# Turning the position bias once on the chip instead of every head's queries and probabilities, with three loop ends and a VectorE order rewritten

## The chip, the cores and the metric

The kernel runs on one core of one Trainium2 chip. The metric is device time in microseconds (us). TensorE (PE) does the matrix products, PEld is its weight load; VectorE (DVE), ScalarE (ACT) and GpSimd (POOL) do the elementwise work; SyncE (SP) issues most loads from memory, GpSimd the others. Before the change three runs took 1019.01, 1020.89 and 1020.94 us.

## The reference

A sequence of 256 tokens of width 1024 goes through two transformer layers with modulation by a condition vector, and through a third block (pooling and recurrence, MLP, gated embedding). What the change touches is the attention of the two layers, and the last chunks of three feed-forward parts:

```python
def t5_bucket(rel):                      # distance -> one of 32 buckets
    n = jnp.maximum(rel, 0)
    ...
# layer 0, per head; layer 1 does it twice per head and subtracts
s_own = jnp.einsum('bhqd,bhkd->bhqk', qb, k_own).astype(jnp.float32) + bias_own[None].astype(jnp.float32)
s_own = jnp.where(rel_own >= 0, s_own, NEG_INF)
p = jax.nn.softmax(jnp.concatenate([s_sel, s_own], axis=-1), axis=-1).astype(v.dtype)
...
a = p[:, :, 0] - lam_full * p[:, :, 1]   # layer 1
o = rms_norm(o, subln_g) * (1.0 - lambda_init)
def swiglu(h, w_in, w_out):
    g, u = jnp.split(h @ w_in, 2, axis=-1)
    return (jax.nn.silu(g) * u) @ w_out
# third block:  h = h + jnp.square(jax.nn.relu(z @ w_up[l])) @ w_down[l]
```

The bias of a score depends only on query minus key.

## The kernel before

**Slabs.** All weights stream through a ring of three buffers as slabs of 128x2048 f32 (1 MB). A slab is loaded into `raw` (SP queue, L355), rounded by ScalarE into `w_hi` (L903, `split_hi`), its rest is put by VectorE into `w_lo` (L1238, `split_lo`), and TensorE multiplies it in three products, hi by hi, lo by hi, hi by lo (L507 to L509, `three`), with 48 matmuls of 256 columns (`col_slab`, `v_slab`) or 48 of 512 columns (`row_slab`). `slab_done` counts the slabs that TensorE has finished, `slab_lo` those that VectorE has split; the load of slab n waits for `slab_lo` of slab n - 3. Each engine runs its instructions in the order in which its block is written; semaphores join the blocks.

**Start.** The modulation matrices of layer 0 (eight loads of 1 MB with rows of 4 KB, five of them into `ada_raw`, three into `raw`) are added up by VectorE (L1246, L1250; `ada_acc` counts two for each load). Then come the split of slab 0, the modulated input `h_hi`, `h_lo` (L1326, L935, L1338), and slabs 0 (queries), 1 (keys), 2 (values) of the first pair of heads. GpSimd writes the bias over all distances as one line of 384 numbers for each head, stores it to memory (L479), waits until `ada_acc` is 12 (L483), and loads it back with one shift for each partition into `bias` (128 x 8 heads x 384, L486, 1.5 MB). Then it issues the next loads of modulation matrices into `ada_raw` (L465), which wait for `ada_acc` 12, 14 and 16.

**Flip.** A load with a shift that grows with the partition gives a bias whose row p belongs to query 127 - p. So ScalarE copies the queries out of PSUM in reversed order (L1018), and the transposed probabilities in reversed order again (L992).

**A pair of heads.** TensorE: query slab, key slab, transposes of the probabilities of the pair before (`turn_probs`), scores (L694, L695), product of probabilities and values of the pair before (`attend`), value slab, and in layer 1 four transposes of the pair before (L679, `turn_heads`), which wait for `head_scaled`. VectorE's `pair` (L1486): split of slab n + 2, modulation, split of n + 3, then in layer 1 `biased` (L1413: scores plus bias into `prob`, maxima, negated maxima `maxes`) and `heads_normalised` (L1477: `hid<-ps,hrs`, which raises `head_scaled`), then the split of n + 4, then `normalised` (divides by the sums of ScalarE's exponentials, L983, L985). In layer 0 `biased` stands behind the split of n + 4.

**Ends of the feed-forward parts.** A chunk of 256 hidden columns takes two slabs in and one out (the third block: one in and one out). Hidden values are made from the in-slabs' results (L1054, L1548; third block L1822, L1170), rounded by ScalarE (L1058, L1172) and their rest taken by VectorE (L1554, L1827, which raises `hid_lo_ready`). The last two out-slabs are done together (`row_last_two`, L554): 12 matmuls of the last but one, then a wait for `hid_lo_ready` of the last chunk. In the last chunk ScalarE and VectorE do the hidden values first, and the split of slab n + 4 (third block n + 3), which belongs to the next stage, last.

## Time and profile before

| | |
|---|---|
| median of three runs | 1020.89 us |
| profiled execution, device time | 1020.94 us |
| its span | 1019.2 us |
| busy PE, PEld, DVE, ACT | 92%, 84%, 67%, 46% of the span |
| granted TensorE clock, mean | 0.971 of full speed |
| DMA | 213.00 MB, 209 GB/s over the span |

The span is the part that the profile covers, 1.7 us shorter than the device time. Busy shares are averages over stages with different limits: TensorE is nearly always busy, so what counts is each place where it waits, and each engine that is late there.

### The profile page before, as it was taken

How to read it: one execution, taken by the hardware profiler on the slowest of the kernel's cores; microseconds unless marked ns; L12 is line 12 of the kernel's file. 1: busy time of each engine (PE TensorE's matmuls, PEld its weight loads, DVE VectorE, ACT ScalarE, POOL GpSimd, SP SyncE). 2: the span in 40 equal slices, each digit the busy share in tenths (PEclk: the TensorE clock that was granted, in tenths of full speed). 3: DMA queues.
4: the chain of work that ended last, by engine and by line, in shares of the span. 5: the costliest groups of instructions: out<-in, count | busy, mean ns of one | idle time of the engine just before them, and what ended most of it. 6: DMA issues, size and time to landing. Idle time of an engine off the chain costs nothing.

```text
span 1019.2 us, 15585 instructions
## 1 busy us (share of the span) xinstructions
PE 940.8 (92%) x6301; PEld 861.1 (84%) x6301; DVE 683.6 (67%) x793; ACT 471.7 (46%) x599; POOL 37.3 (4%) x93
## 2 busy tenths in 40 slices
PE   1699998999999989999899999997997999999985
PEld 1699977999999979997789999996986999999864
DVE  5788877968767778887754444456895554555555
ACT  2254445434334345766554343434483544354553
POOL 2101100100000000000000000000000000000000
PEclk9799999999999999999999999998999999999988
DMA  8999960989779645655245556662444656665511
GB/s 336 369 329 325 342 227 36 356 296 338 272 268 364 233 151 165 207 209 170 75 165 176 196 174 214 200 217 92 143 152 139 197 175 193 181 203 187 178 69 41
DMA packets 127840, 213.00 MB, mean 209 GB/s; under 512 B 4673, under 2 KB 97970, under 8 KB 127794
## 3 DMA queue, kind: packets, MB, share of 16 engines
q1 hardware_dynamic: 116466, 168.82, 49.6%
q0 software_dynamic: 11328, 43.53, 11.6%
q8 instruction: 33, 0.54, 0.2%
q14 instruction: 13, 0.11, 0.0%
HBM read 211.28 MB, written 1.06 MB: 208 GB/s over the span
## 4 chain that ended last, share of the span: by engine, by line
PE 79%; DVE 9%; ACT 5%; DMA 4%; issue 2%; SPq 0%; DVEq 0%; ACTq 0%
PE ps L507 25%; PE ps L509 24%; PE ps L508 24%; DMA raw<-in_moba_w_qkv 3%; DVE w_lo L1238 2%; ACT w_hi L903 2%; DMA ada_raw<-in_ada_w 1%; DVE yg L1326 1%; DVE ada_sum L1250 1%; PE ps L694 1%; PE ps L580 1%; PE ps L595 1%; DVE h_lo L1338 1%; DVE yg L1333 1%; ACT h_hi L935 1%
## 5 line engine op out<-in xcount | busy, mean ns | idle before, releaser
L1238 DVE TENSOR_TENSOR w_lo<-raw,w_hi 128x2048 fp32r<-128x2048 f32 x145 | 331.8, 2290 | 202.5 <-ACT w_hi L903 202.3
L903 ACT ACTIVATE w_hi<-raw 128x2048 fp32r<-128x2048 f32 x145 | 276.7, 1910 | 245.3 <-PE ps L509 227.2
L507 PE MATMUL ps<-h_hi,w_hi 128*128 128x256 f32 x1312 | 376.9, 287 | 11.5 <-DVE h_lo L1338 9.7
L508 PE MATMUL ps<-h_lo,w_hi 128*128 128x256 f32 x1312 | 374.5, 285 | 0.0
L509 PE MATMUL ps<-h_hi,w_lo 128*128 128x256 f32 x1312 | 374.3, 285 | 0.0
L507 PEld LDWEIGHTS ps<-h_hi,w_hi 128*128 128x128 f32 x1312 | 255.2, 194 | 15.3 <-issue 11.4
L508 PEld LDWEIGHTS ps<-h_lo,w_hi 128*128 128x128 f32 x1312 | 255.2, 194 | 1.2
L509 PEld LDWEIGHTS ps<-h_hi,w_lo 128*128 128x128 f32 x1312 | 255.1, 194 | 0.0
L507 PE MATMUL ps<-w_hi,o_hi 128*128 128x512 f32 x264 | 106.0, 402 | 4.7 <-issue 1.7
L509 PE MATMUL ps<-w_hi,o_lo 128*128 128x512 f32 x264 | 103.5, 392 | 0.0
L508 PE MATMUL ps<-w_lo,o_hi 128*128 128x512 f32 x264 | 103.5, 392 | 0.0
L1250 DVE SCALAR_TENSOR_TENSOR ada_sum<-ada_raw,c_act,ada_sum 128x1024 f32<-128x1024 f32 x51 | 65.4, 1282 | 4.4 <-DMA ada_raw<-in_ada_w 3.2
L507 PEld LDWEIGHTS ps<-w_hi,o_hi 128*128 128x128 f32 x264 | 50.1, 190 | 15.5 <-issue 3.8
L509 PEld LDWEIGHTS ps<-w_hi,o_lo 128*128 128x128 f32 x264 | 49.8, 189 | 10.9
L508 PEld LDWEIGHTS ps<-w_lo,o_hi 128*128 128x128 f32 x264 | 50.1, 190 | 9.1
L507 PE MATMUL ps<-w_hi,hid_hi 128*128 128x512 f32 x144 | 57.1, 397 | 0.1
L507 PE MATMUL ps<-w_hi,h_hi 128*128 128x256 f32 (+1 forms) x160 | 50.9, 318 | 6.4 <-DVE w_lo L1238 5.4
L508 PE MATMUL ps<-w_lo,hid_hi 128*128 128x512 f32 x144 | 56.2, 390 | 0.0
L509 PE MATMUL ps<-w_hi,hid_lo 128*128 128x512 f32 x144 | 56.0, 389 | 0.0
L508 PE MATMUL ps<-w_lo,h_hi 128*128 128x256 f32 (+1 forms) x160 | 49.8, 311 | 0.0
L509 PE MATMUL ps<-w_hi,h_lo 128*128 128x256 f32 (+1 forms) x160 | 49.6, 310 | 0.0
L1054 ACT ACTIVATE silu_g<-ps 128x512 f32<-128x512 f32 x22 | 13.1, 596 | 78.3 <-PE ps L509 78.3
(241 smaller groups left out, 964.5 us busy)
## 6 DMA issues: line engine op xcount, KB each, us to landing
raw<-in_ffn_w_in SPq DMA_DIRECT2D x44, 1024.0 KB, 5.2
ada_raw<-in_ada_w POOLq DMA_DIRECT2D x40, 1024.0 KB, 7.5
raw<-in_ffn_w_out SPq DMA_DIRECT2D x22, 1024.0 KB, 5.0
raw<-in_w_up SPq DMA_DIRECT2D x16, 1024.0 KB, 5.7
raw<-in_w_down SPq DMA_DIRECT2D x16, 1024.0 KB, 4.9
raw<-in_moba_w_qkv SPq DMA_DIRECT2D x12, 1024.0 KB, 8.5
raw<-in_diff_w_qkv SPq DMA_DIRECT2D x12, 1024.0 KB, 5.2
raw<-in_w_in SPq DMA_DIRECT2D x6, 1024.0 KB, 5.1
```

What stands on the lines that cost most here:

```text
L507: T.matmul(out_ap, hi_s, hi_m, start=start, stop=False, skip_group_check=True)
L508: T.matmul(out_ap, hi_s, lo_m, start=False, stop=False, skip_group_check=True)
L509: return T.matmul(out_ap, lo_s, hi_m, start=False, stop=stop, skip_group_check=True)
L580: last = T.matmul(ps[:, banks[c]], ones[:], ada_sum[:, slot, half(c)], start=True, stop=True)
L595: last = T.matmul(ps[:, TURN[z][2 * t + c], f * P:(f + 1) * P], xt[:, t, fs], diag[:, t], start=True, stop=True)
L694: T.matmul(late, q[rs, hh, P:S], k[rs, hh, :], start=True, stop=True)
L903: A.activation(w_hi[:, n.place], raw[:, n.place], ACT.Copy).then_inc(slab_hi, 1)
L935: A.activation(h_part(h_hi, t, c), turned_tile(t, c), ACT.Copy).then_inc(hi_ready, 1)
L1054: A.activation(silu_g[:], ps[:, n.place], ACT.Silu).then_inc(silu_ready, 1)
L1238: V.tensor_tensor(w_lo[:, n.place], raw[:, n.place], w_hi[:, n.place].bitcast(F32), ALU.subtract).then_inc(slab_lo, 1)
L1250: V.scalar_tensor_tensor(out=ada_sum[:, slot], in0=buffer[:, k], scalar=scalars[k], in1=ada_sum[:, slot], op0=ALU.mult, op1=ALU.add)\
L1326: last = V.tensor_scalar(turned_tile(t, c)[:, f], ps[:, TURN[z][2 * t + c], f * P:(f + 1) * P], gains[:, k:k + 1], mods[:, shift, k:k + 1] ...
```

## The change

- GpSimd builds `flip`, a matrix with ones on the other diagonal. The wait for `ada_acc` ahead of the bias load is gone.
- TensorE multiplies `flip` with the loaded bias in six blocks of 128x512 (f32): three ahead of slab 0, three between the key slab and the first scores. ScalarE copies each result back over `bias`. The key slab waits for the first three copies; the first scores and the first `biased` wait for all six.
- ScalarE's copies of queries and of transposed probabilities are plain. The early load of the Exp table (L975) is gone; a load stands ahead of the first exponential instead.
- In layer 1 VectorE splits slab n + 4 ahead of `biased` and `heads_normalised`.
- The last chunks of the three feed-forward parts are no longer written apart: the split of the next stage's slab stands ahead of the last hidden values' rounding and rest, as in all other chunks.

```diff
@@ gpsimd
+            G.memset(flip[:], 0.0).then_inc(ident_step, 1)
+            pool.wait_ge(ident_step, 3)
+            G.affine_select(out=flip[:], in_=flip[:], compare_op=ALU.not_equal, fill=1.0, base=1 - P,
+                            pattern=[[1, P]], channel_multiplier=1).then_inc(ident_step, 1)
...
-            pool.wait_ge(ada_acc, 2 * 6)
             for first, at, width in ((0, 0, S), (P, S, P)):
@@ tensor
+            pe.wait_ge(ident_step, 4)
+            pe.wait_ge(bias_loaded, 32)
             pe.wait_ge(mod_ready, 2)
+            def flip_bias(blocks):
+                for b in blocks:
+                    T.matmul(ps[:, FLIP_BANKS[b]], flip[:], bias_flat[:, b * 512:(b + 1) * 512], start=True,
+                             stop=True).then_inc(bias_turned, 1)
             pe.wait_ge(tab_ready, 2)
+            flip_bias(range(3))
...
                     col_slab(n, 2 * l if first else None)
+                    if l == 0 and first:
+                        pe.wait_ge(bias_ready, 3)
                     col_slab(n + 1)
...
+                    elif l == 0:
+                        flip_bias(range(3, 6))
+                        pe.wait_ge(bias_ready, 6)
                     scores(pairs * 3 + 2)
@@ scalar
-            A.preload_act_table(ACT.Exp)
+            def bias_out(blocks):
+                for b in blocks:
+                    act.wait_ge(bias_turned, b + 1)
+                    A.activation(bias_flat[:, b * 512:(b + 1) * 512], ps[:, FLIP_BANKS[b]], ACT.Copy)\
+                        .then_inc(bias_ready, 1)
+            bias_out(range(3))
...
-                    A.activation(qkv[:, 0].rearrange("p h (t s) -> p (h t) s", t=ST),
-                                 ps[:, n.place].rearrange("p (u s) -> p u s", u=2 * ST)[:, :, ::-1], ACT.Copy,
-                                 scale=(HALF if l else HD) ** -0.5).then_inc(qkv_out, 1)
+                    A.activation(qkv[:, 0], ps[:, n.place], ACT.Copy, scale=(HALF if l else HD) ** -0.5)\
+                        .then_inc(qkv_out, 1)
                     split_hi(n + 3)
                     act.wait_ge(slab_done, n.plus(2))
                     A.activation(qkv[:, 1], ps[:, (n + 1).place], ACT.Copy).then_inc(qkv_out, 1)
+                    if l == 0 and first:
+                        bias_out(range(3, 6))
...
-                        if chunk == FF_CHUNKS - 1:
-                            hidden_hi(base + chunk + 1, chunk % 2)
-                            split_hi(n + 4)
-                            continue
@@ vector
                     step_ada(1)
-                    if l:
-                        biased(pairs + 1, 2 * j)
-                        if not first:
-                            heads_normalised(j)
                     split_lo(n + 4)
-                    if l == 0 and first:
-                        dve.wait_ge(bias_loaded, 32)
                     if l == 0 and not first:
                         heads_low(pairs, ds(2 * j - 2, 2))
-                    if l == 0:
-                        biased(pairs + 1, 2 * j)
+                    if l == 0 and first:
+                        dve.wait_ge(bias_ready, 6)
+                    biased(pairs + 1, 2 * j)
+                    if l and not first:
+                        heads_normalised(j)
                     step_ada(2)
...
                         if chunk == FF_CHUNKS - 1:
                             gate_row(1, ((FFN[0] + 1) % RING, MISC), 9)
-                            split_lo(n + 2)
-                            split_lo(n + 3)
-                            hidden(n, chunk + 1)
-                            hidden_lo(chunk + 1, chunk % 2)
-                            step_ada(3)
-                            split_lo(n + 4)
-                            continue
```

VectorE in the loop over pairs of layer 1, before; `w_lo` is a split, `prob` and `sums` are `biased`, `hid` ends `heads_normalised`:

```order
L1238 TENSOR_TENSOR w_lo<-raw,w_hi 128x2048 [waits slab_hi]
L1423 ISA [waits s_done]
L1423 TENSOR_TENSOR prob<-ps,bias 128x256
...
L1432 TENSOR_REDUCE sums<-prob 128x4 [waits s_biased]
L1433 TENSOR_REDUCE sums<-prob 128x4
L1435 TENSOR_SCALAR maxes<-sums 128x8 [waits s_max]
L1479 RECIPROCAL hrs<-hrms 128x4 [waits head_rms]
L1481 TENSOR_TENSOR hid<-ps,hrs 128x512 [waits head_rstd]
...
L1238 TENSOR_TENSOR w_lo<-raw,w_hi 128x2048 [waits slab_hi]
L1440 RECIPROCAL rsums<-sums 128x8 [waits s_exp]
```

The same place after the change:

```order
L1241 TENSOR_TENSOR w_lo<-raw,w_hi 128x2048 [waits slab_hi]
...
L1241 TENSOR_TENSOR w_lo<-raw,w_hi 128x2048 [waits slab_hi]
L1426 ISA [waits s_done]
L1426 TENSOR_TENSOR prob<-ps,bias 128x256
...
L1435 TENSOR_REDUCE sums<-prob 128x4 [waits s_biased]
L1436 TENSOR_REDUCE sums<-prob 128x4
L1438 TENSOR_SCALAR maxes<-sums 128x8 [waits s_max]
L1482 RECIPROCAL hrs<-hrms 128x4 [waits head_rms]
L1484 TENSOR_TENSOR hid<-ps,hrs 128x512 [waits head_rstd]
L1443 RECIPROCAL rsums<-sums 128x8 [waits s_exp]
```

The second split has moved from behind `hid` to ahead of `prob`.

VectorE at the end of layer 0's feed-forward part, before (`hid` hidden values, `hid_lo` their rest, `ada_sum` a modulation step):

```order
L1238 TENSOR_TENSOR w_lo<-raw,w_hi 128x2048 [waits slab_hi] x2
L1548 TENSOR_TENSOR hid<-silu_g,ps 128x512 [waits hid_lo_ready,slab_done,silu_ready]
L1554 TENSOR_TENSOR hid_lo<-hid,hid_hi 128x512 [waits hid_hi_ready]
L1250 SCALAR_TENSOR_TENSOR ada_sum<-ada_raw,c_act,ada_sum 128x1024 [waits ada_acc,ada_loaded_0]
L1250 SCALAR_TENSOR_TENSOR ada_sum<-ada_raw,c_act,ada_sum 128x1024 [waits ada_acc]
L1238 TENSOR_TENSOR w_lo<-raw,w_hi 128x2048 [waits slab_hi]
```

And after:

```order
L1241 TENSOR_TENSOR w_lo<-raw,w_hi 128x2048 [waits slab_hi]
L1253 SCALAR_TENSOR_TENSOR ada_sum<-ada_raw,c_act,ada_sum 128x1024 [waits ada_acc,ada_loaded_0]
L1253 SCALAR_TENSOR_TENSOR ada_sum<-ada_raw,c_act,ada_sum 128x1024 [waits ada_acc]
L1241 TENSOR_TENSOR w_lo<-raw,w_hi 128x2048 [waits slab_hi]
L1548 TENSOR_TENSOR hid<-silu_g,ps 128x512 [waits hid_lo_ready,slab_done,silu_ready]
L1241 TENSOR_TENSOR w_lo<-raw,w_hi 128x2048 [waits slab_hi]
L1554 TENSOR_TENSOR hid_lo<-hid,hid_hi 128x512 [waits hid_hi_ready]
```

The modulation step and the last split now stand ahead of `hid_lo`.

GpSimd at the start, before and after (only the wait of the first row differs):

```order
L486 DMA bias<-bias_line 128x8x256 [waits ada_acc,line_stored]
L486 DMA bias<-bias_line 128x8x128
L488 MEMSET inv_t 128x1 x16
```

```order
L491 DMA bias<-bias_line 128x8x256 [waits line_stored]
L491 DMA bias<-bias_line 128x8x128
L493 MEMSET inv_t 128x1 x16
```

The bias load no longer waits for the sixth modulation matrix.

## Rows read from the trace of the kernel before

**Rows 1.** The page: busy times by engine.

```profile
PE 940.8 (92%) x6301; PEld 861.1 (84%) x6301; DVE 683.6 (67%) x793; ACT 471.7 (46%) x599; POOL 37.3 (4%) x93
```

**Rows 2.** Timeline (start, length, instruction, idle time before), layer 1, VectorE.

```profile
418.82 0.42 DVE L1423 TENSOR_TENSOR prob<-ps,bias 128x256 f32<-128x256 f32 x1 [0.50 <-PE ps L695]
...
422.90 0.17 DVE L1435 TENSOR_SCALAR maxes<-sums 128x8 f32<-128x8 f32 x1
...
423.24 0.69 DVE L1481 TENSOR_TENSOR hid<-ps,hrs 128x512 f32<-128x512 f32 x1
424.83 2.29 DVE L1238 TENSOR_TENSOR w_lo<-raw,w_hi 128x2048 fp32r<-128x2048 f32 x1 [0.90 <-ACT w_hi L903]
```

**Rows 3.** Timeline, same pair, TensorE and ScalarE.

```profile
425.79 0.60 PE L679 MATMUL ps<-ident,hid 128*128 128x128 f32 x4
...
426.11 0.51 ACT L983 ACTIVATE prob<-prob,maxes 128x256 f32<-128x256 f32 x1
...
429.64 0.58 ACT L1030 ACTIVATE qkv<-ps 128x512 f32<-128x512 f32 x1
```

**Rows 4.** Timeline, TensorE, two idle times of the same length.

```profile
987.21 0.79 PE L507 MATMUL ps<-w_hi,h_hi 128*128 128x512 f32 x1 [2.74 <-DVE w_lo L1238]
...
998.53 0.47 PE L507 MATMUL ps<-w_hi,h_hi 128*128 128x512 f32 x1 [2.71 <-DVE w_lo L1238]
```

**Rows 5.** Windows of 1 us: busy times by engine, granted clock, DMA share, GB/s.

```profile
993.00:994.00 1.00, 1.00 (x5) 0.82 (x4) 0.59 (x1) 0.38 (x1) 0.00 (x0) 0.82 0.00 0
997.00:998.00 1.00, 0.00 (x0) 0.00 (x0) 1.00 (x1) 0.00 (x0) 0.00 (x0) 1.00 0.00 0
47.00:48.00 1.00, 1.00 (x7) 1.00 (x7) 1.00 (x1) 0.00 (x0) 0.00 (x0) 0.56 1.03 394
```

**Rows 6.** DMA issues (KB, us to landing), then timeline of GpSimd and ScalarE, start.

```profile
bias_line<-silu_g POOLq DMA_DIRECT2D x1, 12.0 KB, 5.5
...
28.04 1.81 POOL L486 DMA_DIRECT2D bias<-bias_line  x2 [19.12 <-DVE ada_sum L1250]
...
32.16 1.91 ACT L903 ACTIVATE w_hi<-raw 128x2048 fp32r<-128x2048 f32 x1 [9.91 <-DMA raw<-in_moba_w_qkv]
```

**Rows 7.** DMA queues (packets, MB, share): windows 29:32 (first row) and 35:38.

```profile
q1 hardware_dynamic: 1037, 1.05, 110.2%
...
q0 software_dynamic: 211, 0.80, 81.0%
q1 hardware_dynamic: 209, 0.21, 24.3%
```

**Rows 8.** Timeline, TensorE: slab 0, first scores, two 128x512 f32 products.

```profile
42.12 0.55 PE L507 MATMUL ps<-h_hi,w_hi 128*128 128x256 f32 x1 [6.64 <-DVE h_lo L1338]
...
57.07 0.70 PE L694 MATMUL ps<-qkv 128*128 128x256 f32 x2 [0.69 <-ACT qkv L1023]
...
134.93 1.98 PE L580 MATMUL ps<-ada_sum,ones 128*128 128x512 f32 x4 [0.90 <-ACT pt L992]
```

**Rows 9.** Timeline, ScalarE: reversed and plain copy of 128x512.

```profile
53.42 0.58 ACT L1018 ACTIVATE qkv<-ps 128x512 f32<-128x512 f32 x1
...
56.43 0.59 ACT L1023 ACTIVATE qkv<-ps 128x512 f32<-128x512 f32 x1
```

**Rows 10.** Timeline, ends of the feed-forward parts: VectorE, then TensorE.

```profile
360.75 0.69 DVE L1548 TENSOR_TENSOR hid<-silu_g,ps 128x512 f32<-128x512 f32 x1 [1.09 <-PE ps L509]
362.14 0.69 DVE L1554 TENSOR_TENSOR hid_lo<-hid,hid_hi 128x512 fp32r<-128x512 f32 x1 [0.70 <-ACT hid_hi L1058]
...
363.24 0.39 PE L507 MATMUL ps<-w_hi,hid_hi 128*128 128x512 f32 x1
...
372.81 2.05 PE L595 MATMUL ps<-diag,xt 128*128 128x128 f32 x16 [1.24 <-DVE diag L1311]
...
702.27 1.03 PE L602 MATMUL ps<-ident,xt 128*128 128x128 f32 x8
...
962.20 0.50 PE L507 MATMUL ps<-w_hi,hid_hi 128*128 128x512 f32 x1
```

More of the change, by code:

```diff
@@ L69 @@
 MISC = 3
+FLIP_BANKS = [3, 2, 1, 6, 7, 5]
 FF_ACC = [4, 5, 6, 7]
@@ L176, in build @@
         ident = sb("ident", [P, P])
+        flip = sb("flip", [P, P])
         ones = sb("ones", [P, P])
@@ L310, in build @@
             sem(n) for n in ("lru_in", "inv_ready", "rel_loaded", "late_loaded"))
-        lam_loaded = sem("lam_loaded")
+        lam_loaded, bias_turned, bias_ready = sem("lam_loaded"), sem("bias_turned"), sem("bias_ready")
         def first_mod_place(m):
@@ L991, in copy_turned @@
                     both = slice(banks[0], banks[1] + 1, banks[1] - banks[0])
-                    A.activation(pt[:].rearrange("p h (b s) -> p h b s", b=3),
-                                 ps[:, both, 0:LINE].rearrange("p h (b s) -> p h b s", b=3)[:, :, :, ::-1], ACT.Copy)\
-                        .then_inc(pt_ready, 1)
+                    A.activation(pt[:], ps[:, both, 0:LINE], ACT.Copy).then_inc(pt_ready, 1)
                 def heads_out(pairs, j, at):
@@ L1069, in _ @@
                         split_hi(n + 3)
-                        if chunk == FF_CHUNKS - 1:
-                            hidden_hi(base + chunk + 1, chunk % 2)
-                            split_hi(n + 4)
-                            continue
-                        if chunk % 2 == 0:
+                        if chunk % 2 == 0 and chunk < FF_CHUNKS - 1:
                             i = chunk // 2 - 1
@@ L1081, in _ @@
                 else:
-                    with act.Fori(0, (FF_CHUNKS - 3) // 2) as i:
+                    with act.Fori(0, (FF_CHUNKS - 1) // 2) as i:
                         for c2 in range(2):
@@ L1089, in _ @@
                             hidden_hi(i * 2 + (base + c2 + 2), 1 - c2)
-                    for chunk in (FF_CHUNKS - 2, FF_CHUNKS - 1):
-                        n = Slab(FFN[l] + 3 * chunk - 1)
-                        split_hi(n + 2)
-                        gated(n)
-                        split_hi(n + 3)
-                        if chunk < FF_CHUNKS - 1:
-                            split_hi(n + 4)
-                        hidden_hi(base + chunk + 1, chunk % 2)
-                    split_hi(n + 4)
                 last = FFN[l] + 3 * FF_CHUNKS - 1
@@ L1174, in _ @@
             squared(H0 + 1, 0)
-            with act.Fori(0, (UP_CHUNKS - 4) // 3) as i:
+            with act.Fori(0, (UP_CHUNKS - 1) // 3) as i:
                 for c3 in range(3):
@@ L1180, in _ @@
                     squared(i * 3 + (H0 + c3 + 2), (c3 + 1) % 3)
-            for chunk in range(UP_CHUNKS - 3, UP_CHUNKS):
-                n = Slab(MLP + 2 * chunk - 1)
-                split_hi(n + 2)
-                if chunk < UP_CHUNKS - 1:
-                    split_hi(n + 3)
-                squared(H0 + chunk + 1, chunk % 3)
-            split_hi(n + 3)
             act.wait_ge(p_turned, 1)
@@ L1592, in _ @@
                             step_ada(1)
-                        else:
+                        elif chunk < FF_CHUNKS - 1:
                             dve.wait_ge(ada_hi_ready, i + 1)
@@ L1601, in _ @@
                         hidden_lo(chunk + 1, chunk % 2)
-                        if even:
+                        if even and chunk < FF_CHUNKS - 1:
                             dve.wait_ge(ada_reduced, i + 5)
@@ L1663, in _ @@
                         hidden(n, base + chunk + 1)
-                        if chunk < FF_CHUNKS - 1:
-                            split_lo(n + 4)
+                        split_lo(n + 4)
                         hidden_lo(base + chunk + 1, chunk % 2)
-                    split_lo(n + 4)
             y_variance(3, 0)
@@ L1836, in _ @@
             squared_lo(H0 + 1, 0)
-            with dve.Fori(0, (UP_CHUNKS - 4) // 3) as i:
+            with dve.Fori(0, (UP_CHUNKS - 1) // 3) as i:
                 for c3 in range(3):
@@ L1843, in _ @@
                     squared_lo(i * 3 + (H0 + c3 + 2), (c3 + 1) % 3)
-            for chunk in range(UP_CHUNKS - 3, UP_CHUNKS):
-                n = Slab(MLP + 2 * chunk - 1)
-                split_lo(n + 2)
-                rectified(n, H0 + chunk + 1)
-                if chunk < UP_CHUNKS - 1:
-                    split_lo(n + 3)
-                squared_lo(H0 + chunk + 1, chunk % 3)
-            split_lo(n + 3)
             dve.wait_ge(p_hi_ready, 1)
```

## The prediction

> **What bounds the kernel now.** I read the page first. TensorE is busy for 940.8 of 1019.2 us [rows 1]: a microsecond is won or lost only where TensorE itself waits, or runs at half its clock. So every edit is asked one thing: what stands in front of the next thing TensorE waits for? Then I read its timeline for idle times, the timelines of VectorE and ScalarE around each edited place, windows of 1 us for the clock, and the DMA queues at the start. Times below are of the profiled execution, 1020.94 us on the device, 1.7 more than its span and 0.05 above the median 1020.89.
>
> **The reversed copies.** The copy of 128x512 with reversed order took 0.58 us, the plain one 0.59 [rows 9]. Making copies plain gains nothing, on the path or off it. The Exp table load moves to a place where ScalarE waits for maxima anyway: nothing.
>
> **Layer 1's pairs of heads.** In the first pair in which both stand, `biased` starts at 418.82, its negated maxima end at about 423.0, and `hid<-ps,hrs` at 423.9 [rows 2]. TensorE comes to the four transposes that need it at 425.79 without having waited [rows 3]: 1.9 us to spare. After the change VectorE must first split slab n + 4. ScalarE's half of that split is not ready before 424.83 (the row shows VectorE idle for it), as it stands behind ScalarE's work on the heads, and the change leaves it there. So VectorE waits until 424.83, splits until 427.0 (2.2 us from start to next start), spends 4.2 us on `biased` and maxima (418.82 to 423.0), and 0.9 us on the heads: `hid` is ready at 432.1. TensorE waits from 425.79 for 6.3 us. The transposes are in the middle of its stream, so the next query slab waits behind them, though its split is long done.
>
> To this comes the clock. TensorE's granted clock has two levels, 2.4 and 1.2 GHz. After an idle time of 6.64 us TensorE began at 42.12 [rows 8] at the lower one and kept it until about 47.9 (mean 0.56 in the window from 47 to 48); after 2.74 us idle it began at 987.21 and the clock rose at 993.4 [rows 4, 5]. That is 5.8 and 6.1 us at half speed, so 2.9 to 3.1 us lost. Once, an idle time of 2.71 us went by at full clock [rows 4, 5]. I take 2.9 for an idle time of 6.3, which is near the 6.64. Price of a pair 6.3 + 2.9 = 9.2 us, and three pairs have the wait (the first one has no heads to turn): 27.6 us. Below: 19 without any loss of clock. Above: 28.2.
>
> What is late next in these pairs? The exponentials start at 431.3 instead of 426.11 and take 3.5 us (426.11 to 429.64, [rows 3]), then division 2.9 us: probabilities at 437.7, needed after two more slabs of 5.8 us, at 444 or later. ScalarE's next split ends at about 438, VectorE's at 440.5, and the value slab needs it at 447. No second wait, and none that makes the first shorter: the pattern repeats, since everything else is counted from the scores. In the first pair `biased` comes 2.2 us later, which two slabs hide.
>
> **The start.** Two things change. First, the bias is loaded early. The store of the line was issued by 8.9 (28.04 less 19.12 idle) and takes 5.5 us to land [rows 6]; so the bias load goes out at about 14 instead of 28.04, and its 1.57 MB go ahead of the last modulation matrices and of slab 0, 4 us of traffic. Second, GpSimd's three next loads of modulation matrices (3.15 MB, counted for `ada_acc` 12, 14, 16) no longer stand behind the bias. Before, slab 0 got the engines for itself, 1.05 MB in 3 us, and landed at 32.16, just as GpSimd's queue began [rows 6, 7]. From 35 to 38 both queues had work: as many packets each (211 and 209), but 0.80 MB against 0.21 [rows 7]. A slab on SP's queue has rows of 1 KB, a modulation matrix rows of 4 KB, so the slab gets a fifth: 0.07 MB/us instead of 0.35.
>
> After the change slab 0 meets that traffic. Its turn came at 29.2 (32.16 less 3.0); with the bias ahead it comes at about 32.5. GpSimd's 3.15 MB at 0.27 MB/us last 11.7 us, in which slab 0 gets 0.82 MB; the rest takes 0.7: it lands at about 44.5, 12.3 us late. What follows is a chain (both halves of the split, then the modulated input, 42.12 less 32.16 = 10.0 us, all on VectorE in order), so TensorE starts slab 0 at 54.5.
>
> Flips 0 to 2 fall into the idle time ahead of it: two f32 products of 128x512 took 1.98 us at full clock [rows 8], so three take 3.0, or 5.9 at half; both fit into 6.64. They even help: TensorE comes to slab 0 with its clock up, and the 5.8 us at half speed (2.9 lost) go away. Slabs 0 and 1 took from 42.12 to 56.4; after, 11.4 us plus about 1 us for the second half of the input: until 67. Flips 3 to 5 then stand in the open: 3.0 us and the last copy, 0.7, before the scores: 70.8 instead of 57.07 [rows 8]. Start: +13.7 us. TensorE is the bound from there through layer 0's pairs, so nothing gives it back.
>
> The lower end of this term: slab 0 not late at all. Then the products end about 2.3 earlier (clock), the flips fill that, and the scores come 0.8 us late. The upper end is 16, with the bias served whole before the last modulation matrix and a queue that never empties. I take 13.7, as rows 7 show the fifth directly on the slab behind, of the same form.
>
> The Trainium skill ("Trainium Kernel Development and Optimization", Key Constraints) says that loads issued from SP, ACT and POOL all run on the same 16 engines and interleave, and that issuing from several only saves issue time. Read as "the order doesn't matter, the bytes are the same", it would give the 0.8; that is rival A. The skill's page "DMA: Bandwidth & Descriptors" (Queues, rings and completion order) says that an engine goes round between its queues packet by packet; by that, queues share by packets and not by bytes, the trace agrees (211 against 209), and it gives the 13.7.
>
> **The three ends.** Layer 0: the last in-slab is done at 360.7; ScalarE then does the next stage's split (1.9 us) ahead of rounding (0.6), until 363.2; VectorE splits from 362.6 to 364.8 and ends the rest at 365.5. TensorE wants it at 363.24; before it was there at 362.8 [rows 10]. It waits 2.3 us. But VectorE's modulation step and split (4.7 us) no longer stand between the rest and the norm, and TensorE's 1.24 us idle at 372.81 [rows 10] go: net +1.0. Layer 1: the same 2.3 us, and TensorE ran without idle time into the transposes at 702.27, so nothing comes back: +2.3. Third block: the rest ends at about 964.1 where TensorE went on at 962.20 [rows 10]: +2.0. Sum 5.3. Below 3.3, if the norms give back more; above 11, if the clock falls in two of them, which idle times of 2.7 did once and once not.
>
> **Sum.** 27.6 + 13.7 + 5.3 = 46.6; 1020.9 + 46.6 = 1067.5.
>
> **Rivals.**
> A. The start costs only its open flips: queues share so that slab 0 keeps its time. For it: the bytes are the same, and TensorE had 6.64 us of idle time. Against: rows 7. 1020.9 + 27.6 + 0.8 + 5.3 = 1054.6.
> B. The clock stays up through the waits in layer 1, as at 998.53. Against: that idle time was 2.71, this is 6.3. 1067.5 less 8.7 = 1058.8; with A 1045.9.
> C. Faster: the flips ahead of slab 0 keep the clock up, worth 2.9 us at one place, slab 1. It decides if slab 0 is not late, flips 3 to 5 hide behind the key copy, and VectorE's order in layer 1 fits into the 1.9 us to spare. Then 1018. Against: the split alone takes 2.2 and can't start before 424.83.
> D. Layer 1's wait isn't there, because the transposes' input comes by another way or ScalarE's split comes earlier: 1067.5 less 27.6 = 1040; with A 1027.
> E. Layer 0's pairs lose too, as each pair's modulation loads and slabs run late after the start: +10, 1077.
>
> **Chances.** The forecast 0.55, A (alone or with B) 0.2, B alone 0.08, D 0.05, E 0.08, C 0.02, no change 0.02. The likeliest gives 1067. The range goes from 1046 (A with B) to 1077 (E). A change of under 0.2% (2 us) can't be told from none here: faster 0.02, same 0.02, slower 0.96.
>
> **What the profile after would show.** L1484 (`hid<-ps,hrs`) ending 13.3 us after the pair's scores instead of 5.1; three idle times of about 6.3 us ahead of TensorE's transposes in the loop of layer 1, released by VectorE, each with the clock at half for some 6 us behind it. Slab 0's rounding on ScalarE at about 44.5, and the first scores at 71: if they come at 58, A holds. Idle times of 2 to 2.3 us ahead of the last 12-matmul groups of the three parts, and 1.24 us less idle time in layer 0's norm. Copies out of PSUM unchanged. The forecast is wrong if TensorE goes from value slab to transposes without a wait in layer 1, or if the first scores stay below 60.

## The result, and the profile after

The changed kernel took 1060.92 us in the median of four timed runs (1060.42 to 1062.11) against 1020.91 for the kernel before (1019.01 to 1021.64): a ratio of 1.0394, 95% interval 1.0369 to 1.0419, or 40.0 us more. The forecast was 1067, with a range of 1046 to 1077. The profiled execution took 1058.68 us on the device, with a span of 1057.0 us; before it was 1020.94 and 1019.2. The 1.7 us outside the span are the same in both, so the trace has to explain 37.8 us.

The page of the changed kernel, its busy times, its granted clock in 40 slices, and one group of instructions:

```profile
PE 954.5 (90%) x6307; PEld 868.5 (82%) x6313; DVE 684.0 (65%) x793; ACT 475.3 (45%) x605; POOL 37.4 (4%) x95
...
PEclk9799999999999999889999999999899899999998
...
L512 PE MATMUL ps<-w_hi,hid_hi 128*128 128x512 f32 x144 | 58.6, 407 | 6.6 <-DVE hid_lo L1554 4.4
```

Beside [rows 1], VectorE has the same work (684.0 against 683.6 us) and ScalarE 3.6 us more, the six bias copies. TensorE is busy for 13.7 us longer although only six products were added: at the lower clock the same products last longer. The other 24 us are TensorE standing still. Before, slices 17 and 18 of the clock row stood at 9. Now, where layer 1's pairs lie, they have gone down to 8.

**Layer 1's pairs.** The timeline of the changed kernel (start, length, instruction, idle time before), VectorE and ScalarE of the first pair with heads to turn, then the three turns on TensorE:

```profile
432.58 2.29 DVE L1241 TENSOR_TENSOR w_lo<-raw,w_hi 128x2048 fp32r<-128x2048 f32 x1 [4.12 <-ACT w_hi L922]
434.79 0.42 DVE L1426 TENSOR_TENSOR prob<-ps,bias 128x256 f32<-128x256 f32 x1
...
439.16 0.69 DVE L1484 TENSOR_TENSOR hid<-ps,hrs 128x512 f32<-128x512 f32 x1
...
430.65 1.90 ACT L922 ACTIVATE w_hi<-raw 128x2048 fp32r<-128x2048 f32 x1
...
439.90 1.11 PE L693 MATMUL ps<-ident,hid 128*128 128x128 f32 x4 [6.20 <-DVE hid L1484]
...
469.92 1.12 PE L693 MATMUL ps<-ident,hid 128*128 128x128 f32 x4 [6.19 <-DVE hid L1484]
...
500.28 1.11 PE L693 MATMUL ps<-ident,hid 128*128 128x128 f32 x4 [6.20 <-DVE hid L1484]
```

These are the rows that answer to [rows 2, 3]. VectorE sits idle for 4.12 us, since ScalarE's rounding of slab n + 4 ends only at 432.55; then it splits, adds the bias, takes the maxima, and only then comes to the heads. TensorE, which had come to this place without a wait, waits 6.2 us, three times. The clock of the first turn, in windows (the column ahead of the last two is the granted clock):

```profile
437.00:438.00 1.00, 0.00 (x0) 0.00 (x0) 0.97 (x1) 0.00 (x0) 0.00 (x0) 0.81 1.05 373
438.00:440.00 2.00, 0.10 (x1) 0.10 (x2) 1.78 (x5) 0.92 (x5) 0.00 (x0) 0.50 0.76 264
...
444.00:445.00 1.00, 1.00 (x9) 1.00 (x8) 0.96 (x5) 1.00 (x1) 0.00 (x0) 0.78 0.00 0
```

The clock falls during the idle time and is at the lower level until about 444.5, 4.5 us after TensorE has gone on. Behind the other two turns the stretch is 5.2 us (until 475.2) and 5.6 us (until 505.9).

**The start.** The same landmarks as in [rows 6, 8]: bias load, GpSimd's next three loads, the rounding of slab 0, the first flips, the first scores:

```profile
13.47 1.81 POOL L491 DMA_DIRECT2D bias<-bias_line  x2 [5.05 <-DMA bias_line<-silu_g]
...
37.15 2.10 POOL L467 DMA_DIRECT2D ada_raw<-in_ada_w  x3 [21.30 <-DVE ada_sum L1253]
...
37.93 1.91 ACT L922 ACTIVATE w_hi<-raw 128x2048 fp32r<-128x2048 f32 x1 [15.19 <-DMA raw<-in_moba_w_qkv]
...
42.57 5.46 PE L647 MATMUL ps<-bias,flip 128*128 128x512 f32 x6 [1.77 <-DVE mods L1269]
...
63.19 0.48 PE L708 MATMUL ps<-qkv 128*128 128x256 f32 x1 [0.69 <-ACT bias L997]
```

The bias load went out at 13.5 as forecast (about 14), slab 0's rounding came 5.8 us late (37.93 against 32.16), and the scores 6.1 us late (63.19 against 57.07). The DMA queues from 35 to 38 us (packets, MB, share of the engines) show SP's queue alone, where [rows 7] had 211 packets of GpSimd's beside 209 of SP's:

```profile
q1 hardware_dynamic: 1033, 1.04, 109.0%
q14 instruction: 1, 0.01, 0.8%
```

**The three ends.** TensorE at the place of each ([rows 10] for before), and the clock behind the first and the middle one:

```profile
371.85 0.50 PE L512 MATMUL ps<-w_hi,hid_hi 128*128 128x512 f32 x1 [2.25 <-DVE hid_lo L1554]
...
727.59 0.67 PE L512 MATMUL ps<-w_hi,hid_hi 128*128 128x512 f32 x1 [2.19 <-DVE hid_lo L1554]
...
999.19 0.50 PE L512 MATMUL ps<-w_hi,hid_hi 128*128 128x512 f32 x1 [2.19 <-DVE hid_lo L1818]
...
373.00:376.00 3.00, 3.00 (x9) 2.32 (x8) 0.77 (x2) 0.69 (x2) 0.00 (x0) 0.50 0.94 325
728.00:730.00 2.00, 2.00 (x6) 1.58 (x5) 0.00 (x0) 0.00 (x0) 0.00 (x0) 0.50 0.92 290
```

The waits of 2.2 us are there. Behind the first and the second one the clock was at the lower level for 3.4 us each (372.8 to 376.2 and 727.8 to 731.2), behind the third it stayed up.

A landmark is an instruction that both traces have; how much later it starts after the change is its shift. The growth of the shift from landmark to landmark gives the account: start 6.1; end of layer 0 1.6 (first scores of layer 1 at 404.90 instead of 397.15); layer 1's pairs 23.4 (the norm's second group of products at 536.97 instead of 505.84); end of layer 1 4.1 (746.91 instead of 711.71); end of the third block 1.8 (1015.83 instead of 978.79); 0.8 over the last 40 us, where stretches at the lower clock changed their places. The sum is 37.8.

### The profile page after: what moved, and what is told of

The parts are those of the page before. It is cut to its first block, busy times and chain, and to the rows that moved or that the text cites. A ratio compares the mean times of both kernels' runs of the same rounds, so it can differ in the third digit from the quotient of the medians.

```text
span 1057.0 us, 15644 instructions
## 1 busy us (share of the span) xinstructions
PE 954.5 (90%) x6307; PEld 868.5 (82%) x6313; DVE 684.0 (65%) x793; ACT 475.3 (45%) x605; POOL 37.4 (4%) x95
## 4 chain that ended last, share of the span: by engine, by line
PE 79%; DVE 9%; ACT 5%; DMA 3%; issue 3%; SPq 0%; DVEq 0%; ACTq 0%
PE ps L512 25%; PE ps L513 24%; PE ps L514 24%; ACT w_hi L922 2%; DVE w_lo L1241 2%; DMA raw<-in_moba_w_qkv 2%; DMA raw<-in_ada_w 1%; DVE yg L1329 1%; PE ps L708 1%; PE ps L647 1%; PE ps L585 1%; DVE h_lo L1341 1%; PE ps L600 1%; DVE yg L1336 0%; ACT h_hi L954 0%
```

## The experiments

Each kernel is the kernel before with one part of the change, the changed kernel with one part taken back, or one suspected cost added. All are compared with runs of the kernel before on the same chip. Medians of timed runs, with the difference and its interval worked out from the ratio's, and the difference of the two profiled executions:

| kernel | median us | before | difference (95%) | profiled, difference |
|---|---|---|---|---|
| layer 1's order alone | 1045.73 | 1019.97 | +25.8 (22.4 to 27.8) | +24.7 |
| the three ends alone | 1028.84 | 1019.97 | +8.9 (5.6 to 11.6) | +7.2 |
| the start alone | 1027.22 | 1019.97 | +7.3 (4.9 to 9.3) | +5.6 |
| layer 1's order, kept busy | 1038.96 | 1019.97 | +19.0 (15.7 to 21.1) | +18.2 |
| early bias load alone | 1028.31 | 1021.46 | +6.9 (4.0 to 9.1) | +7.3 |
| flips, late bias load | 1023.77 | 1021.46 | +2.3 (0.5 to 3.8) | +3.3 |
| start, loads ahead of the loop | 1031.35 | 1021.46 | +9.9 (6.1 to 11.6) | +10.7 |
| early load and two instructions | 1026.09 | 1021.22 | +4.9 (3.1 to 7.6) | +3.2 |
| end of layer 0 alone | 1021.34 | 1021.22 | +0.1 (-0.7 to 1.9) | +1.0 |
| changed, layer 1's order back | 1034.38 | 1021.22 | +13.2 (9.8 to 15.1) | +14.6 |
| zeros at the start | 1020.05 | 1021.46 | -1.4 (-2.7 to 0.9) | +2.6 |
| zeros, and h ahead of slab 1 | 1018.88 | 1021.22 | -2.3 (-3.8 to -0.4) | +0.2 |

Single executions of one kernel lie 1 to 7 us apart, so for effects of 1 or 2 us I read the shift of a landmark in the trace.

### Layer 1's order alone

```diff
-                    if l:
-                        biased(pairs + 1, 2 * j)
-                        if not first:
-                            heads_normalised(j)
                     split_lo(n + 4)
...
-                    if l == 0:
-                        biased(pairs + 1, 2 * j)
+                    biased(pairs + 1, 2 * j)
+                    if l and not first:
+                        heads_normalised(j)
```

> The kernel before with the new VectorE order of layer 1 alone (the split of slab n+4 ahead of the bias addition and of the head normalisation). Theory (three waits of 6.2 us at the turn of the heads, each followed by 4.9 to 5.8 us at the half clock): +23.4 us, so about 1044.3; the first kernel's forecast term was +27.6 (1048.5). Rival, waits without a clock part: 3 x 6.2 = +18.6 (1039.5). Rival, the layer-1 loss in the changed kernel came partly from its start being late: under +18.

Measured +25.8; in the profile the first scores of layer 1 shift by 0.6 us and the norm's second group of products behind the pairs by 24.25, so the pairs cost 23.65. TensorE's three waits and the place where something came back, timeline:

```profile
432.75 1.12 PE L679 MATMUL ps<-ident,hid 128*128 128x128 f32 x4 [6.21 <-DVE hid L1481]
462.93 1.11 PE L679 MATMUL ps<-ident,hid 128*128 128x128 f32 x4 [6.20 <-DVE hid L1481]
493.35 1.12 PE L679 MATMUL ps<-ident,hid 128*128 128x128 f32 x4 [6.21 <-DVE hid L1481]
503.71 1.55 PE L580 MATMUL ps<-ada_sum,ones 128*128 128x512 f32 x3 [0.90 <-ACT pt L992]
```

Both rivals fall: the order alone makes the whole of this term, and more than the waits' 18.6.

### Layer 1's order, with TensorE kept busy through the wait

```diff
                     if l and not first:
+                        keep_warm(n.place, 27)
                         turn_heads(j)
```

> The kernel before with the new VectorE order of layer 1, and 27 products of zeros (128x512 bf16) on TensorE between the value slab and the turn of the heads, to keep TensorE busy through the 6.2 us wait. Theory (part of the layer-1 loss is the clock): the three half-clock stretches go and the run is 5 to 8 us faster than the one with the order alone (about 1037 to 1039). Rival, the loss is the wait alone: same time as the order alone, within 1 us, or up to 1 us slower.

Measured 6.8 us faster than the order alone (1038.96 against 1045.73, in one set of runs; the spans differ by 6.5). The timeline and one window of this kernel:

```profile
427.50 6.00 PE L589 MATMUL ps<-zeros 128*128 128x512 bf16 x27
433.88 0.65 PE L679 MATMUL ps<-ident,hid 128*128 128x128 f32 x4 [0.37 <-DVE hid L1482]
...
430.00:460.00 30.00, 29.60 (x220) 24.61 (x218) 19.56 (x35) 16.11 (x35) 0.70 (x1) 1.00 0.55 193
```

In the kernel with the order alone the same window had a granted clock of 0.89:

```profile
430.00:460.00 30.00, 23.95 (x182) 23.36 (x182) 17.57 (x30) 16.10 (x35) 0.70 (x1) 0.89 0.49 173
```

The transposes start at the same distance from the scores, VectorE's delay is untouched, and still a quarter of the loss goes. So the loss has two parts: about 18.6 us of waiting and some 7 of lower clock behind it. The rival that the wait is all of the loss falls.

### The three ends alone, and the end of layer 0 alone

```diff
                         if chunk == FF_CHUNKS - 1:
...
                             split_lo(n + 3)
-                            hidden(n, chunk + 1)
-                            hidden_lo(chunk + 1, chunk % 2)
-                            step_ada(3)
-                            split_lo(n + 4)
-                            continue
```

(VectorE at the end of layer 0, which then does its last chunk in the order of the others; ScalarE likewise. The kernel with all three ends does so in layer 1 and the third block too.)

> The kernel before with only the three last-chunk orders changed (both feed-forward ends and the squared-ReLU MLP's end). Theory, read off the shift of landmarks in the trace after: +1.6 (layer 0) + 4.1 (layer 1) + 2.0 (MLP) = +7.7, so 1028.6. The forecast's terms: +5.3 (1026.2). Rival, the clock falls at none of the three: 2.3 + 2.2 + 2.0 = +6.5 less what the clock gives back, +4.5 or below.

> The kernel before with the last-chunk order of layer 0's feed-forward block alone changed. The forecast's term: +1.0. What the three ends together showed: +2.8 us at layer 1's first scores, of which 1.7 come back by the end of layer 1's pairs (a half-clock stretch of before at the bias-turn there is gone) and 0.9 at the next normalisation: so +0.2 to +1.2 in the end (1021 to 1022). Rival, the 2.25 us wait is paid in full: +2.3 or more.

All three: +8.9, in the profile +7.2, so the rival of 4.5 or below falls. In that trace, too, the clock fell behind the first and the second wait (3.4 us each) and not behind the third. End of layer 0 alone: nothing that the timing tells from zero, +1.0 in the profile. The place itself lost much more. The timeline of the kernel with only layer 0's end, TensorE at the end, at layer 1's first scores and behind layer 1's pairs:

```profile
365.76 0.50 PE L507 MATMUL ps<-w_hi,hid_hi 128*128 128x512 f32 x1 [2.25 <-DVE hid_lo L1550]
...
400.10 0.71 PE L694 MATMUL ps<-qkv 64*128 64x256 f32 x4 [0.69 <-ACT qkv L1023]
...
480.69 1.98 PE L580 MATMUL ps<-ada_sum,ones 128*128 128x512 f32 x4 [0.90 <-ACT pt L992]
...
507.07 2.05 PE L595 MATMUL ps<-diag,xt 128*128 128x128 f32 x16 [2.69 <-DVE diag L1307]
```

Against the kernel before, the scores are 2.95 us late (397.15 before). That is nearly the wait of 2.25, plus 1.7 for 3.4 us at the lower clock behind it (366 to 370), less the 1.24 us of idle time in the norm, which are gone as forecast. But the norm's products behind layer 1's pairs are only 1.23 late (505.84 before) and the next in-slab 0.3 (518.58 against 518.26): the first four-product group takes 1.98 us at the full clock, while before the clock was at the lower level from 478 to 481.4:

```profile
478.00:480.00 2.00, 2.00 (x3) 0.82 (x3) 1.25 (x2) 1.52 (x1) 0.00 (x0) 0.50 0.02 7
```

Nothing in the code between these places differs. The trace with all three ends, shifted by the same 2.9 us there, lacks this slow stretch as well; the one with the start alone, shifted by 5.5, has it (from 483 on). That the shift decides it is likely but not shown: each kernel has one trace, and the mean granted clock of the kernel before alone went from 0.967 to 0.976 between its executions. So +1.0 came out as the forecast had it, but as the sum of a larger loss and of something given back further on. The rival that the 2.25 us are paid in full (+2.3 or more) falls.

### The start alone

```diff
-            pool.wait_ge(ada_acc, 2 * 6)
...
+            flip_bias(range(3))
...
+            bias_out(range(3))
```

(and the other parts of the change at the start: the flip matrix, the second three flips, the plain copies.)

> The kernel before with only the start changed (bias table loaded in natural order 14 us earlier, turned by six TensorE products and copied back, ScalarE's copies without the reversed read, no table preload). Theory: +6.1 (1027.0), set by slab 0's split, 5.8 us later behind the modulation weights that the bias load delays. The forecast's term: +13.7 (1034.6). Rival, only the flips cost: +0.8 (1021.7). If device time less span is still 4 us as in the changed kernel and not 1.7, the 2.3 us outside the span come from this part: then +8.4 (1029.3).

Measured +7.3; in the trace the attention output of layer 0 begins at 133.20 instead of 127.63, so 5.6. Neither the forecast's 13.7 nor rival A's 0.8. (The time outside the span is 1.7 us here as everywhere: 1026.56 against 1024.9. The 4 us of the expectation compare a median with the span of another execution.) Which of the start's two halves does it?

### The early bias load alone, and the flips alone

The first takes only the wait out of GpSimd's stream (the one line above). The second has all of the start's change and that wait again:

```diff
+            pool.wait_ge(ada_acc, 2 * 6)
             for first, at, width in ((0, 0, S), (P, S, P)):
```

> The kernel before with only GpSimd's wait ahead of the bias load removed: the table is loaded (in the order of before, no flips) some 14 us earlier. Theory (the start's loss comes from the load that goes ahead of the modulation weights): slab 0's split at 37.9 instead of 32.2 us and +5.8 us in all (1025.8), slab 0's products still partly at the half clock. Rival, the flips and their copies make the start's loss: within 1 us of before.

> The kernel before with the changed start, but GpSimd's wait ahead of the bias load kept: flips without the early load. Theory: the table lands at about 39 us, three flips at the half clock push slab 0's products from 42.1 to 44.5 but these then run at the full clock (2.7 us back), and the second three with their copies add 2.6 to 3 us in the chain ahead of the scores: +2.6 us (1022.6), between +0.8 and +5. Rival, the flips hold the start back as the whole changed start does: +6 or more.

The early load alone costs +6.9, as much as the whole changed start. Without it the flips cost +2.3. Together that is 9.2 and not 7.3: in the early load alone slab 0 ran at the lower clock from 49.08 to 55.1, where in the changed kernel, behind the flips, the clock was up by 48.5. In this kernel the first half of them ran from 40.08, behind the bias that lands at 40, and slab 0's rounding was at 32.12, not late. The rival that the flips hold the start back falls; the load does. But the early load alone did not quite behave as expected: slab 0's rounding came at 39.12, and slab 1's at 48.38 against 45.84 in the changed kernel. GpSimd's timeline shows why:

```profile
31.78 0.70 POOL L465 DMA_DIRECT2D ada_raw<-in_ada_w  x1 [16.01 <-DVE ada_sum L1249]
34.92 0.71 POOL L465 DMA_DIRECT2D ada_raw<-in_ada_w  x1 [2.44 <-DVE ada_sum L1249]
37.62 0.70 POOL L465 DMA_DIRECT2D ada_raw<-in_ada_w  x1 [1.99 <-DVE ada_sum L1249]
```

Here the three loads go out one by one, each when its sum is done, as the forecast had it, and not together at 37.15.

### The loads ahead of the loop, and two more instructions of GpSimd

```diff
+            for c3 in range(3):
+                load_ada(0, 0, (G_A + c3) * D, c3, 2 * (8 + c3 - 2))
-            with pool.Fori(0, PAIRS) as j:
+            with pool.Fori(1, PAIRS) as j:
```

(on top of the changed start), and, on top of the early load alone, a matrix that nothing uses:

```diff
+            G.memset(flip[:], 0.0).then_inc(flip_step, 1)
+            pool.wait_ge(flip_step, 1)
+            G.affine_select(out=flip[:], in_=flip[:], compare_op=ALU.not_equal, fill=1.0, base=1 - P,
+                            pattern=[[1, P]], channel_multiplier=1).then_inc(flip_step, 1)
```

> The kernel before with the changed start, and GpSimd's first three modulation loads written out instead of as the first turn of its loop. In the changed kernel they were issued at 37.15 us, 5.9 us after the sum that they wait for, behind slab 0. Theory (the loop's entry holds them, and if issued early they share the engines with slab 0 by packets, as the forecast had it): issued at 31.4 us, slab 0's split later than 37.9 by several us, total +8 to +14 (1028 to 1034). Rival, something else holds them: issued at 37 again, total as the changed start alone, +6 to +7. Rival, issued early and no collision: issued at 31.4, split at 38, +6 to +7.

> The early bias load alone, plus the two GpSimd instructions that build the flip matrix (a memset and an affine_select, used by nothing). Theory (GpSimd's program code is brought in blocks of its own, and two more instructions ahead of its loop put the loads' code into the next block, which comes through the full DMA engines): the three modulation loads are issued together at 36 to 38 us instead of one by one from 31.8, a 0.01 MB instruction packet lands 1 to 2 us ahead of them, slab 0's split is at 38.0 instead of 39.1 and the run is 0.5 to 1.5 us faster than the early load alone. Rival, the flip products or the loop hold them: issued at 31.8 as with the early load alone.

With the loads written out, they were issued at 31.72, 34.49 and 37.21. The windows of 35 to 38 and 38 to 41 us in this kernel's queues:

```profile
q1 hardware_dynamic: 551, 0.55, 57.3%
q0 software_dynamic: 142, 0.58, 50.5%
...
q0 software_dynamic: 242, 0.93, 78.7%
q1 hardware_dynamic: 246, 0.25, 24.1%
```

So the sharing by packets is as the forecast took it: 242 packets and 0.93 MB against 246 and 0.25. But it strikes late. Issued at 31.72, the load has one packet in the window from 35 to 36 and none before, and by then slab 0 is nearly through: its rounding is at 38.98, 1.05 us later than in the changed kernel. Slab 1's is at 48.49, 2.65 later, and the scores come at 64.46 instead of 63.19. The run's +9.9 lies in the expected range, but the time lost by slab 0 doesn't: it was to be several us and was one.

Two instructions that build an unused matrix had the opposite effect. GpSimd and ScalarE in that kernel:

```profile
37.04 2.11 POOL L466 DMA_DIRECT2D ada_raw<-in_ada_w  x3 [20.93 <-DVE ada_sum L1254]
...
38.10 1.91 ACT L907 ACTIVATE w_hi<-raw 128x2048 fp32r<-128x2048 f32 x1 [15.89 <-DMA raw<-in_moba_w_qkv]
```

The loads go out together at 37.04 again, the rounding is at 38.10 instead of 39.12, and the run is 2.2 us faster (1026.09 against 1028.31; each against its own runs of before, 2.0). The two intervals overlap, so the timing alone does not show this; the landmark does, in one trace each: the scores come at 61.82 instead of 64.21. So neither the flip products, absent here, nor the loop, the same in both, hold them. One packet of 0.01 MB on the instruction queue lands between 35 and 36 us, 1 to 2 us ahead of the loads; it does so in the changed kernel and (34 to 35) in the one with late bias load, where the loads are held for 6.00 us with "issue" as the reason. That GpSimd waits there for its own program code, whose blocks the two instructions shift, fits the traces of all these starts. It is still inferred: the trace doesn't say whose code a packet carries, and the expected gain (0.5 to 1.5) was below the 2.0 to 2.2 of the medians.

### The parts together

```diff
-                    split_lo(n + 4)
...
+                    if l:
+                        biased(pairs + 1, 2 * j)
+                        if not first:
+                            heads_normalised(j)
+                    split_lo(n + 4)
...
-                    biased(pairs + 1, 2 * j)
-                    if l and not first:
-                        heads_normalised(j)
+                    if l == 0:
+                        biased(pairs + 1, 2 * j)
```

(VectorE in the changed kernel, layer 1's order as before.)

> The changed kernel with VectorE's order in layer 1 as before. Theory (the parts add up): 1060.9 less 23.4 to 25.8, so 1035.1 to 1037.5. Rival, the parts overlap, so that the other changes cost less without it or more: outside 1034 to 1039.

Measured 1034.38, a little under the 1035.1 to 1037.5; against its own runs of before +13.2. The parts alone gave 25.8 + 8.9 + 7.3 = 42.0 where the whole gave 40.0, within what the intervals leave. No large part depends on another.

### A better start

The changed kernel did one thing well: its flips ran in the idle time ahead of slab 0. They were at the lower clock (42.57 to 48.03), but the clock rose with slab 0's first products, where in the kernel before it rose 5.8 us into them. Can the kernel before have that without the rest?

```diff
             pe.wait_ge(tab_ready, 2)
+            keep_warm(MISC, 20)
```

and on ScalarE the key slab's copy ahead of the split of slab n + 3, in the first pair alone:

```diff
-                    split_hi(n + 3)
+                    if l or not first:
+                        split_hi(n + 3)
                     act.wait_ge(slab_done, n.plus(2))
                     A.activation(qkv[:, 1], ps[:, (n + 1).place], ACT.Copy).then_inc(qkv_out, 1)
+                    if l == 0 and first:
+                        split_hi(n + 3)
```

> The kernel before with 20 products of zeros (128x512 bf16) in TensorE's idle time ahead of slab 0, and in the first pair of layer 0 the key slab's copy ahead of the split of slab n+3 on ScalarE. Theory: slab 0 runs at the full clock from its first product as it did in the changed kernel, 2.7 us sooner done, and the scores start 2.4 us earlier: 1017.6 to 1018.5. Rival, the next slab's load takes it up again (slab 2's split ends at 55.75 us): within 1 us of before.

Unclear: -1.4, interval -2.7 to +0.9; in the trace the scores come at 56.39, only 0.68 us sooner. TensorE in that kernel:

```profile
46.81 0.39 PE L507 MATMUL ps<-h_hi,w_hi 128*128 128x256 f32 x1 [1.06 <-DVE h_lo L1342]
```

TensorE was fast enough to meet the next wait, the last parts of the modulated input, which on ScalarE stood behind slab 1's split. So that goes behind them:

```diff
             for unit, (t, c) in enumerate(BY_HALF):
-                if unit == 2:
-                    split_hi(Slab(1))
                 hi_part(0, unit, t, c)
+            split_hi(Slab(1))
```

> The kernel before with 20 products of zeros ahead of slab 0, the key slab's copy ahead of the split of slab n+3 in the first pair of layer 0, and on ScalarE the last two parts of h ahead of slab 1's split instead of behind it (with that split ahead, slab 0 ran at the full clock but waited 1.06 us for h_lo, and the scores came only 0.7 us sooner). Theory: no wait for h_lo, slab 1 done at about 54, scores at 55 to 56 and 1.0 to 2.2 us faster than before. Rival, slab 2's load, landing at 51.7 us, sets the pace: under 0.8 us faster.

Measured 1018.88 against 1021.22: -2.3 us, ratio 0.998 (0.9963 to 0.9996): a small gain, just clear of zero. Timeline:

```profile
55.53 0.70 PE L695 MATMUL ps<-qkv 128*128 128x256 f32 x2 [0.69 <-ACT qkv L1024]
```

The scores come 1.54 us sooner than at 57.07. In the profiled execution this gain does not last: it is still 1.53 at layer 0's attention output (126.10 instead of 127.63), 0.47 at layer 1's first scores (396.68 instead of 397.15), and nothing in the span (1019.4). That execution's 1021.13 us lies in the upper part of the kernel's twelve runs (1016.64 to 1022.92). So that the start is 1.5 us shorter is shown; that the whole kernel is faster rests on twelve against twenty-four runs alone.

## Why the prediction was nearly right, and where it was not

- **Sign and order of the terms** held: layer 1's pairs first, the start second, the ends last. The sum of 46.6 was 6.6 us above the measured 40.0. Against the shifts in the trace (23.4, 6.1 and 7.5) the terms were off by +4.2 in layer 1, +7.6 in the start and -2.2 in the ends; the rest is the tail and the runs' spread.
- **The number alone decides little.** 1060.9 lies 6.6 below the forecast's 1067.5, 6.3 above rival A's 1054.6 and 2.1 above rival B's 1058.8. What separates them is in the traces and the experiments.
- **The wait in layer 1**: forecast 6.3, measured 6.2, at the three places named, released by the instruction named. It could be had to 0.1 us because everything in it was counted in one row of before after the other: ScalarE's split ready at its old distance, then VectorE's split, bias and heads.
- **The clock in layer 1**: 2.9 us a pair was a little high. The lower clock held for 4.5, 5.2 and 5.6 us, half of which is 7.7 us in all, and filling the waits gave 6.8 back. Waits and clock make 18.6 + 7.7 = 26.3, where the trace shows 23.4. The step that failed is that the price of three pairs was taken as the whole term, with nothing given back further on: TensorE's 0.91 us idle ahead of the last pair's probabilities, and its stretch at the lower clock from 478 to 481.4 (1.7 us), existed before and are gone after. 26.3 less 2.6 is 23.7. Rival B (clock stays up) and rival D (no wait) fell.
- **The start** was mis-sized, 13.7 against 6.1. Right were the time of the bias load, the place of flips 0 to 2 in the idle time, their help for slab 0's clock, and flips 3 to 5 in the open. Of slab 0's 12.3 us, where 5.8 were measured, two steps were wrong. The traffic of the bias was to delay slab 0's turn by 3.3 us; the 5.8 came with no packet of GpSimd's beside slab 0, so they all belong to this step, and it was too small. At 0.35 MB/us the bias's 1.57 MB make 4.5 us; what the rest is stays open. The larger error is the other 9.0 us, the step in which slab 0 meets GpSimd's 3.15 MB: nothing of it came. (The forecast's own terms, 32.5 + 11.7 + 0.7, give 44.9 and not 44.5.) The forecast moved the three loads forward since they no longer stood behind the bias, but they are also counted for `ada_acc` 12, 14 and 16, and these sums were themselves delayed by the bias: 12 was reached at 31.3 instead of 27.5. Even where GpSimd issues them at once (31.72) their traffic begins only behind 35, and slab 0 loses 1.05 us to it. In the changed kernel they were held till 37.15 besides, and it lost nothing.
- **Queues share by packets**: true, on the slab that comes behind (242 packets against 246, 0.93 MB against 0.25). Rival A took the bytes alone and 0.8 us; it was right that GpSimd's three loads leave slab 0 alone, and wrong that slab 0 is on time, as the early load by itself cost 6.9. The forecast's rule was right and the time at which it applies was not. The Trainium skill ("DMA: Bandwidth & Descriptors", Queues, rings and completion order) says that an engine turns between its queues packet by packet; these windows agree, once both queues hold something.
- **Layer 0's pairs** (rival E) lost nothing more: the attention output behind them begins at 133.75 instead of 127.63, 6.1 us late like the first scores.
- **The ends**: the three waits were 2.25, 2.19 and 2.19 us, as forecast (2.3, 2.3, 2.0), and the 1.24 us of idle time in layer 0's norm are gone. The term came out at 7.5 (1.6, 4.1, 1.8) against 5.3. The step that failed is the clock, left out of the point: it fell behind the first two waits, and 3.4 us at the lower level cost 1.7 each. In layer 1 wait and clock make 3.9 of the 4.1. In layer 0 they would make 2.7 with the idle time taken off; a stretch at the lower clock of the same length in the norm of before (378 to 383) is gone, and 1.6 is left. The forecast had "above 11, if the clock falls in two of them"; it did fall in two, but cost less than the 2.9 us each that this takes.
- **The copies**: the plain ones took 0.60 and 0.60 us against 0.58 and 0.59 [rows 9]. No gain, as said.
- **The range** held. With the start at 6.1 in place of 13.7 the same sum is 1059.9, close to the measured 1060.9; that is in part luck, as the 4.2 us too many in layer 1 stand against the 2.2 and 0.8 missing in the ends and the tail.

## What to carry to other kernels

When a wait is removed from a load, ask what it stood behind, and then recompute every condition that the following loads wait for: they may be late by the very traffic that the change put ahead. Price a new wait of TensorE with the clock behind it, 2.3 to 2.8 us here for a wait of 6.2 and 1.7 or nothing for one of 2.2, and then look downstream for idle times and slow stretches of the kernel before that the delay will swallow. From the issue of a load to its first packet time passes too, about 4 us at this start. Before a faster TensorE is worth anything, its next input must be ready: zeros ahead of slab 0 gave 0.7 us, and 1.5 once ScalarE's order fitted.

## What the runs showed of the hardware

- An idle time of 2.2 us had the clock fall behind it in two places of the changed kernel (371.85, 727.59) and not in a third (999.19). With the end of layer 0 alone, a slow stretch of 3.4 us is missing from a place 110 us later where the code is the same. Such a gain or loss of 1 to 3 us was not to be had from the length of the idle time.
- Between the issue of a load by GpSimd and its first packet some 4 us passed while SP's queue was full: issued at 31.72, first packet between 35 and 36; in the changed kernel 13.47 (the bias), between 17 and 18, and 37.15, between 41 and 42; in the kernel before 28.04, between 32 and 33. It is no fixed time: issued at 58.72 in the kernel before, a load had its first packets between 60 and 61.
- With two unused instructions more on GpSimd, three loads went out together from 37.04 instead of at 31.78, 34.92 and 37.62, and the first scores came 2.4 us sooner (one trace each). What is put at the top of an engine's stream can decide when its loads go out.
